# Split products of a decoder trunk on one core: the passes as the outer loop and the groups of columns as the inner one

## The chip, the cores and the metric

The kernel runs on one core of one Trainium2 chip. The metric is the device time of one execution in microseconds (us), the median over the runs shown; lower is better. TensorE's clock has two levels here, 1.2 and 2.4 GHz, and the profile lists the granted one as a share of 2.4 GHz.

## The reference, cut to what matters

One step of a two-layer decoder is computed for a prompt of 1024 tokens and for 8 x 4 sample tokens, all with the same weights; the two sets of rows are handled together as R = 1056 rows of width 1024. What concerns us is the back half, in which every product is a plain linear map of all 1056 rows:

```
y = concatenate([att, glr], -1) @ w_out;  x = x + y                # layer 0 only
x = x + (silu(gate) * up) @ w_down[i],  gate, up = split(rmsnorm(x) @ w_up[i])
gate = sigmoid(rmsnorm(x) @ w_ple_gate[i])
x = x + (p[i] @ w_ple[i]) * gate
```

The feed-forward width is 2816, the per-layer input is 256 wide. Layer 1 has a causal pooling in place of the attention and the recurrence. Everything is float32.

## The kernel before, in words

The first 1405 us of the program (input projection, index scores and selection, attention, recurrence) are not touched. Then the stage `back_half` runs to the end: the output projection (`project_out`), the feed-forward of layer 0 (`ffn(0)`), its input embedding (`ple(0)`), the pooling (`pool`), `ffn(1)`, `ple(1)`, and the final norm (`finish`).

**Data.** Activations are kept turned: features on the 128 partitions, the 1056 rows as columns. A PSUM bank holds 512 float32 columns, so the columns are cut into G = 3 groups of GC = 352, and a result tile of 128 features fills three banks: banks 0 to 2 or banks 3 to 5, in turns (banks 6 and 7 serve the norms).

**Split products.** Each operand is held as a rounded part and the rest (index 0 and 1 of a tile's second dimension, type fp32r): `x_split` (in the code `hs`) for the normed rows, `hidden` for the inner feed-forward rows, `pT_split` for the embedding input, `w_split` (`ws`) and `wp_split` for weights. The product is the sum of three passes: w[0]·x[0], w[0]·x[1] and w[1]·x[0]. The function `three_pass` (line 1864) issues the three passes of **one** group of columns into one bank:

```
def three_pass(pe, out, w, x, g, first, last):
    for i, (a, b) in enumerate(((0, 0), (0, 1), (1, 0))):
        m = pe.matmul(out, w[a], x[b][:, g * GC:(g + 1) * GC], start=first and i == 0, stop=last and i == 2)
    return m
```

It is called in a loop over the three groups, so one tile of weights (128 features in, 128 out) gives nine products, which I call a **unit**. A result tile is a loop over d of units: 8 for the products with `x_split` (72 products), 2 for the products with `hidden` and `pT_split` (18 products). All are at line 1868, each with 352 columns. The callers are `project_out` (line 2156), `up_products` (line 2172, gate and up of the feed-forward), `down_products` (line 2194), and `gate` (line 2223) and `ple_product` (line 2241) of `ple`.

**Waits.** TensorE waits at a result tile (or at a unit, where the activations are only being made: `norm.low`, `mix_low`), and signals at the last product of a result tile (`gate_done`, `up_done`, `down_done`, `o_done`, `pgate_done`, `ple_done`) or of a unit (`hs_free`). None of it is inside a unit. DVE takes the finished three banks (lines 2561, 2571, 2584, 2626) while TensorE works on the other three. SP loads the next weights into `w_raw`, ACT (line 2366) and POOL (line 2495) or DVE (line 2533) split them into `w_split`.

**Addresses.** In SBUF a row of `x_split`, `hidden` or `pT_split` takes 1056 x 4 = 4224 bytes on each partition, which is 33 times 128 bytes, and group g begins 1408 bytes (11 times 128) times g behind it. So a group's first byte lies at an even or an odd multiple of 128 bytes from the tile's start. In `x_split` (2 parts of 8 rows) it is the parity of d + g, the same for both parts, and in `pT_split` (2 parts of 2 rows) likewise; in `hidden`, where the two parts are neighbouring rows, it is the parity of part + g. Weight tiles all begin at multiples of 512 bytes.

Of the kernel before, what the change touches and what calls it, by code (L numbers as in the profile page):

```python
# [12 lines left out]
P = 128  # L13
# [16 lines left out]
KD = D // P  # L30
KF = FF // P
NT = SEQ // P
G, GC = 3, R // 3
# [1827 lines left out]

def three_pass(pe, out, w, x, g, first, last):


    for i, (a, b) in enumerate(((0, 0), (0, 1), (1, 0))):
        m = pe.matmul(out, w[a], x[b][:, g * GC:(g + 1) * GC], start=first and i == 0, stop=last and i == 2)  # L1868
    return m


# [111 lines left out]
def back_half(k, ctx, block):  # L1983


    io, ps, xT = k.io, k.ps, k.xT
# [11 lines left out]
    hs = k.hs  # L1998
    mixT = k.hT
    hidden = k.at("hidden", [P, 2, 2, 2, R], F32R, k.hT_at)  # L2000
    wp_split = k.at("wp_split", [P, 2, 2, D], F32R, k.hT_at)
    pT_split = k.at("pT_split", [P, 2, 2, R], F32R, k.hT_at + 4 * 4 * R)
# [4 lines left out]
    last = k.at("last_rows", [TAIL, D], F32, low_at + 4 * 4 * R)  # L2007
# [35 lines left out]
    def split_index(j):  # L2043
        return j if isinstance(j, int) and j < POOL_AT else j - 1
# [9 lines left out]
    def column_tiles(slot, i, d):  # L2054

        at = d * 2 * P + i * P
        return [ws[:, slot, a, at:at + P] for a in range(2)]
# [97 lines left out]
    def _(pe):  # L2155
        def project_out():
            for n in range(KD):
                s = n % 2
                pe.wait_ge(split_ready, n // 2 + 1)
                if n >= 2:  # L2160
                    pe.wait_ge(o_added, n - 1)
                for d in range(KD):
                    if n == 0:
                        pe.wait_ge(mix_low, d + 1)
                    for g in range(G):
                        m = three_pass(pe, ps[:, 3 * s + g, 0:GC], column_tiles(n // 2 % 2, s, d), [hs[:, a, d, :] for a in range(2)],
                                       g, d == 0, d == KD - 1)
                    if n == KD - 1 and d < KD - 1:
                        m.then_inc(hs_free, 1)
                m.then_inc(o_done, 1)  # L2170

        def up_products(x, index, slot, p, gates, before=None, norm=None):


            pe.wait_ge(split_ready, index + 1)
            for i in range(2):
                if gates and before is not None:
                    pe.wait_ge(drained[x], before - 1 + i)
                elif gates:
                    pe.wait_ge(*((o_added, KD - 1 + i) if x == 0 else (m_added, KD - 1 + i)))  # L2180
                else:
                    pe.wait_ge(gate_taken[x], 2 * p + 1 + i)
                for d in range(KD):
                    if norm is not None and i == 0:
                        pe.wait_ge(norm.low, d + 1)
                    for g in range(G):
                        m = three_pass(pe, ps[:, 3 * i + g, 0:GC], column_tiles(slot, i, d), [hs[:, a, d, :] for a in range(2)], g,
                                       d == 0, d == KD - 1)
                    if d == KD - 1:
                        m.then_inc(gate_done[x] if gates else up_done[x], 1)  # L2190
                    if norm is not None:
                        norm.tensor_hook(pe, i, d)

        def down_products(x, index, slot, p, parity, before):

            pe.wait_ge(split_ready, index + 1)
            pe.wait_ge(hidden_ready[x], 2 * p + 2)
            for d in range(KD):
                pe.wait_ge(drained[x], before + 1 + d)
                for i in range(2):  # L2200
                    at = i * D + d * P
                    w_at = [ws[:, slot, a, at:at + P] for a in range(2)]
                    for g in range(G):
                        m = three_pass(pe, ps[:, 3 * (d % 2) + g, 0:GC], w_at, [hidden[:, parity, i, a, :] for a in range(2)], g,
                                       i == 0, i == 1)
                m.then_inc(down_done[x], 1)

        def ffn(x):
            c0, i0 = WS_FFN[x], split_index(FFN_AT[x])
            up_products(x, i0, c0 % 2, 0, True, norm=ffn_norm[x])  # L2210
            up_products(x, i0 + 1, (c0 + 1) % 2, 0, False)
            for t in range((UP - 1) // 2):
                for e in range(2):
                    p, n, before = 2 * t + e, 2 + 3 * e, 2 + 10 * (2 * t + e)
                    up_products(x, 6 * t + (i0 + n), (c0 + n) % 2, p + 1, True, before)
                    up_products(x, 6 * t + (i0 + n + 1), (c0 + n + 1) % 2, p + 1, False)
                    down_products(x, 6 * t + (i0 + n + 2), (c0 + n + 2) % 2, p, e, before)
            down_products(x, i0 + FFN_BLOCKS - 1, (c0 + FFN_BLOCKS - 1) % 2, UP - 1, 0, 10 * (UP - 1))

        def ple(x):  # L2220
            c0, i0 = WS_PLE[x], split_index(PLE_AT[x])

            def gate(n):
                m, s = n // 2, n % 2
                if n < 2:
                    pe.wait_ge(drained[x], LAST_ADD + KD - 1 + n)
                else:
                    pe.wait_ge(term_taken[x], n - 1)
                pe.wait_ge(split_ready, i0 + 1 if m == 0 else i0 + 3 + m)
                for d in range(KD):  # L2230
                    if n == 0:
                        pe.wait_ge(ple_norm[x].low, d + 1)
                    for g in range(G):
                        mm = three_pass(pe, ps[:, 3 * s + g, 0:GC], column_tiles((c0 + m) % 2, s, d), [hs[:, a, d, :] for a in range(2)],
                                        g, d == 0, d == KD - 1)
                    if d == KD - 1:
                        mm.then_inc(pgate_done[x], 1)
                    if n < 2:
                        ple_norm[x].tensor_hook(pe, n, d)

            def ple_product(n):
                pe.wait_ge(pgate_taken[x], n + 1)
                pe.wait_ge(split_ready, i0 + 3)
                for i in range(2):
                    for g in range(G):
                        m = three_pass(pe, ps[:, 3 * (n % 2) + g, 0:GC], [wp_split[:, a, i, n * P:(n + 1) * P] for a in range(2)],
                                       [pT_split[:, a, i, :] for a in range(2)], g, i == 0, i == 1)
                m.then_inc(ple_done[x], 1)

            for m in range(KD // 2):  # L2250
                for f in (gate, ple_product):
                    for s in range(2):
                        f(2 * m + s)
# [68 lines left out]
        def finish():  # L2322
# [18 lines left out]
            for r in range(3, NT + 1):  # L2341
# [4 lines left out]
                turn(r, range(KD)).then_inc(y_turned, 1)  # L2346

        project_out()
        ffn(0)
        ple(0)  # L2350
# [441 lines left out]
```

## Time and profile before

| | |
|---|---|
| median of 3 runs | 3442.07 us (3440.3 to 3446.72) |
| the profiled execution | 3441.68 us, span 3439.9 us |
| mean granted TensorE clock | 0.930 |
| PE busy in the span | 3122.5 us (91%) |
| products at line 1868 | 11,520 (8064 with `x_split`, 3168 with `hidden`, 288 with `pT_split`) |
| back half | from 1405 us to the end |

How to read it: PE is TensorE's matrix products and PEld its weight loads, which the profile lists as rows of their own beside the products. A product's row lasts longer than the distance to the next one, since products are pipelined; the **pace** (start of one product to start of the next) is therefore taken from the starts of two stretches and the number of products between them, not from the mean duration.

### The profile page before, as it was taken

What the parts mean: (1) busy time and instruction counts of PE and PEld (TensorE: products, weight loads), DVE (VectorE), ACT (ScalarE), POOL (GpSimd) and SP (SyncE); (2) the same over time, 40 slices, a digit from 0 to 9 for tenths busy, and PEclk for the clock granted to TensorE, in tenths of its full rate; (3) what the DMA queues carried; (4) which work ended last, traced back from release to release, by engine and by line L of the source; (5) the groups of instructions that cost most, each with busy time, mean ns of one, the idle gap of its engine ahead of it and who ended that gap; (6) DMA issues with size and microseconds to landing.
All of it is one profiled execution on the core that took longest, in us unless ns stands there. A gap on an engine that the chain in (4) does not pass through costs nothing.

```text
span 3439.9 us, 43267 instructions
## 1 busy us (share of the span) xinstructions
PE 3122.5 (91%) x17932; PEld 2698.0 (78%) x17932; DVE 1756.9 (51%) x2159; ACT 756.9 (22%) x1122; POOL 832.4 (24%) x566
## 2 busy tenths in 40 slices
PE   8779996998768566799999999999999999999998
PEld 4664442675235455699999999999799999999998
DVE  3389988898795665333233232363242233233364
ACT  2311342233136221221110110142121011111131
POOL 4325242435400443112212212221011122122120
PEclk9889997998869777899999999999689999999999
DMA  2531110544400320211111111111011111111111
GB/s 89 145 114 44 63 52 19 150 116 142 143 1 1 130 62 24 85 50 50 37 50 50 50 38 50 50 62 33 27 37 38 50 50 40 47 50 50 38 50 57
DMA packets 151194, 208.79 MB, mean 61 GB/s; under 512 B 18631, under 2 KB 113095, under 8 KB 151005
## 3 DMA queue, kind: packets, MB, share of 16 engines
q1 hardware_dynamic: 135909, 155.67, 13.9%
q0 software_dynamic: 15104, 50.47, 5.0%
q8 instruction: 142, 2.33, 0.3%
q14 instruction: 39, 0.32, 0.0%
HBM read 183.56 MB, written 22.78 MB: 60 GB/s over the span
## 4 chain that ended last, share of the span: by engine, by line
PE 57%; DVE 2%; ACT 0%; DVEq 0%; issue 0%; DMA 0%; ACTq 0%
PE ps L1868 53%; PE ps L2312 1%; PE ps L2260 1%; PE ps L2315 1%; DVE square_total L1917 1%; PE ps L1926 0%; DVE x_split L1903 0%; DVE y_rows L2700 0%; DVE xT L2584 0%; PE ps L1954 0%; DMA w_raw<-in_w_out 0%; PE ps L2319 0%; PE ps L2317 0%; DVEq L1918 0%; ACT exact L1911 0%
## 5 line engine op out<-in xcount | busy, mean ns | idle before, releaser
L1868 PE MATMUL ps<-x_split,w_split 128*128 128x352 f32 x8064 | 1309.6, 323 | 10.6 <-DVE w_split L2533 10.6
L1868 PEld LDWEIGHTS ps<-x_split,w_split 128*128 128x128 f32 x8064 | 1301.7, 189 | 11.5 <-DVE w_split L2533 10.7
L2495 POOL TENSOR_TENSOR w_split<-w_raw,w_split 128x2048 fp32r<-128x2048 f32 x76 | 352.2, 4634 | 1543.7 <-ACT w_split L2366 1543.7
L1868 PE MATMUL ps<-hidden,w_split 128*128 128x352 f32 x3168 | 516.8, 324 | 4.3 <-DVE xT L2584 4.3
L1868 PEld LDWEIGHTS ps<-hidden,w_split 128*128 128x128 f32 x3168 | 513.5, 189 | 4.9 <-DVE xT L2584 4.9
L369 PE MATMUL ps<-w_chunk,hT 128*128 128x512 f32 (+2 forms) x912 | 363.0, 552 | 26.2 <-DMA w_chunk<-in_w_in 26.2
L2584 DVE TENSOR_TENSOR xT<-xT,ps 128x1056 f32<-128x1056 f32 x176 | 220.8, 1254 | 231.5 <-PE ps L1868 228.1
L2366 ACT CAST w_split<-w_raw 128x2048 fp32r<-128x2048 f32 x78 | 148.5, 1904 | 847.9 <-PE ps L1868 844.7
L369 PEld LDWEIGHTS ps<-w_chunk,hT 128*128 128x128 f32 (+1 forms) x912 | 160.9, 192 | 204.7 <-issue 174.3
L2561 DVE TENSOR_TENSOR silu<-ps,rstd 128x1056 f32<-128x1056 f32 x44 | 55.3, 1258 | 415.7 <-PE ps L1868 400.4
L2571 DVE TENSOR_TENSOR exact<-silu,ps 128x1056 f32<-128x1056 f32 x44 | 55.2, 1255 | 354.3 <-PE ps L1868 354.3
L1096 DVE MAX8 best<-xT 128x8 f32<-128x384 f32 (+3 forms) x192 | 165.2, 888 | 12.0 <-issue 4.6
L1099 DVE MATCH_REPLACE8 xT<-best,xT 128x384 f32<-128x384 f32 (+3 forms) x192 | 167.2, 876 | 0.0
L978 PE MATMUL ps<-g_uq,g_uk 128*128 128x128 f32 (+1 forms) x464 | 92.7, 366 | 81.9 <-DVE g_uq L786 81.9
L978 PEld LDWEIGHTS ps<-g_uq,g_uk 128*128 128x128 f32 (+1 forms) x464 | 81.2, 265 | 92.6 <-issue 91.7
L2397 ACT ACTIVATE silu<-silu 128x1056 f32<-128x1056 f32 x44 | 47.9, 1089 | 429.7 <-DVE silu L2561 429.7
L594 PE MATMUL ps<-hT,w_gate_tile 128*128 128x352 f32 x384 | 124.3, 460 | 1.2 <-DMA w_gate_tile<-in_w_in 1.2
L492 POOL TENSOR_TENSOR rope_part<-raw,rope 128x512 f32<-128x512 f32 (+3 forms) x72 | 69.1, 981 | 143.5 <-ACT raw L413 117.1
L1081 POOL TENSOR_TENSOR xT<-xT 128x384 f32<-128x384 f32 (+5 forms) x42 | 70.8, 1686 | 84.7 <-ACT xT L1071 82.3
L594 PEld LDWEIGHTS ps<-hT,w_gate_tile 128*128 128x128 f32 x384 | 68.1, 191 | 28.4 <-issue 1.4
L1687 POOL DMA_INDIRECT gathered<-in_cache_k,slot_row x64 | 62.4, 975 | 107.2 <-PE ps L1738 100.9
L2626 DVE TENSOR_TENSOR exact<-ps,rstd 128x1056 f32<-128x1056 f32 x16 | 20.1, 1258 | 116.5 <-PE ps L1868 99.0
(319 smaller groups left out, 3392.0 us busy)
## 6 DMA issues: line engine op xcount, KB each, us to landing
w_raw<-in_w_up SPq DMA_DIRECT2D x44, 1024.0 KB, 5.1
w_raw<-in_w_down SPq DMA_DIRECT2D x22, 1024.0 KB, 4.9
w_chunk<-in_w_in SPq DMA_DIRECT2D x12, 1024.0 KB, 8.0
w_raw<-in_w_ple_gate SPq DMA_DIRECT2D x8, 1024.0 KB, 5.1
xT<-in_x_turned SPq DMA_DIRECT2D x1, 4224.0 KB
xT<-in_x_turned SPq DMA_DIRECT2D x8, 512.0 KB, 6.2
w_gate_tile<-in_w_in SPq DMA_DIRECT2D x8, 512.0 KB, 4.2
w_raw<-in_w_out SPq DMA_DIRECT2D x4, 1024.0 KB, 6.6
```

The lines of the kernel that those rows point to most:

```text
L369: m = pe.matmul(ps[0:n, j % BANKS, 0:width[c]], hT[:, d, r * P:r * P + n], w[:, i % 2, d, 0:width[c]], start=d == 0, stop=d == KD - 1)
L492: pool.tensor_tensor(part[0:n, a, 0:cols].rearrange("p (h t d) -> p h t d", h=heads, t=2), v, table[:, a, :, :][:, None, :, :].broadcast_t ...
L594: m = pe.matmul(ps[:, b + g, 0:GC], w[:, i % 2, d, :], hT[:, d, g * GC:(g + 1) * GC], start=d == 0, stop=d == KD - 1)
L978: m = pe.matmul(ps[0:n, u % 2, h * P:h * P + n], lhs, rhs, start=True, stop=True)
L1081: pool.tensor_tensor(sc, sc, self.relu[:, u % 2, 0:(i + 1) * P], ALU.add).then_inc(self.summed, 1)
L1096: dve.max(best[:, n], mask_of(k, i))
L1099: dve.match_replace(mask_of(k, i), best[:, n], mask_of(k, i), TAKEN)
L1687: pool.indirect_dma_start(got[:, i % RING, :], None, view, bass.IndirectOffsetOnAxis(ap=k.slot_row[:, a, q:q + 1], axis=0)).then_inc(g_lan ...
L1868: m = pe.matmul(out, w[a], x[b][:, g * GC:(g + 1) * GC], start=first and i == 0, stop=last and i == 2)
L2366: act.copy(dst, raw[:, slot, 0:cols]).then_inc(high_made, 1)
L2495: pool.tensor_tensor(dst, raw[:, slot, 0:cols], high_part.bitcast(F32), ALU.subtract).then_inc(split_ready, 1)
L2584: dve.tensor_tensor(xd, xd, bank_cols(ps, 3 * (d % 2)), ALU.add).then_inc(drained[x], 1)
```

## The change

`three_pass` takes the three banks and loops over the groups inside each pass. In a unit, w[0] is now used by six products in a row and w[1] by three, x[0] is walked over its three groups, then x[1], then x[0] again, and the bank changes from each product to the next. The loop over g at the five callers goes.

```diff
-def three_pass(pe, out, w, x, g, first, last):
+def three_pass(pe, bank, w, x, first, last):
 
 
     for i, (a, b) in enumerate(((0, 0), (0, 1), (1, 0))):
-        m = pe.matmul(out, w[a], x[b][:, g * GC:(g + 1) * GC], start=first and i == 0, stop=last and i == 2)
+        for g in range(G):
+            m = pe.matmul(bank[:, g, 0:GC], w[a], x[b][:, g * GC:(g + 1) * GC], start=first and i == 0, stop=last and i == 2)
     return m
...
-                    for g in range(G):
-                        m = three_pass(pe, ps[:, 3 * i + g, 0:GC], column_tiles(slot, i, d), [hs[:, a, d, :] for a in range(2)], g,
-                                       d == 0, d == KD - 1)
+                    m = three_pass(pe, ps[:, 3 * i:3 * i + G, :], column_tiles(slot, i, d), [hs[:, a, d, :] for a in range(2)],
+                                   d == 0, d == KD - 1)
...
-                    for g in range(G):
-                        m = three_pass(pe, ps[:, 3 * (d % 2) + g, 0:GC], w_at, [hidden[:, parity, i, a, :] for a in range(2)], g,
-                                       i == 0, i == 1)
+                    m = three_pass(pe, ps[:, 3 * (d % 2):3 * (d % 2) + G, :], w_at, [hidden[:, parity, i, a, :] for a in range(2)],
+                                   i == 0, i == 1)
```

The other three callers are changed in the same way. Written as (pass, group), a unit's nine products stood in the order 00 10 20, 01 11 21, 02 12 22, and now stand in the order 00 01 02, 10 11 12, 20 21 22.

On TensorE, the rows of the program around the start of the back half (675 products: 576 of `project_out`, 72 of the first gate tile and three units of the second; then the small products of the norm at lines 1926, 1954 and 1958, which are put between units) stood so before:

```order
L1868 MATMUL ps<-x_split,w_split 128x352 x675
L1926 MATMUL ps<-ones,square_total 128x1 x8
L1926 MATMUL ps<-ones,square_total 32x1
L1868 MATMUL ps<-x_split,w_split 128x352 x18
L1954 MATMUL ps<-ident,rstd_tok 128x128 x8
L1868 MATMUL ps<-x_split,w_split 128x352 x18
L1958 MATMUL ps<-ident,rstd_tok 128x32
```

and so now (the file is a line longer at this place, so 1868 reads 1869):

```order
L1869 MATMUL ps<-x_split,w_split 128x352 x675
L1927 MATMUL ps<-ones,square_total 128x1 x8
L1927 MATMUL ps<-ones,square_total 32x1
L1869 MATMUL ps<-x_split,w_split 128x352 x18
L1955 MATMUL ps<-ident,rstd_tok 128x128 x8
L1869 MATMUL ps<-x_split,w_split 128x352 x18
L1959 MATMUL ps<-ident,rstd_tok 128x32
```

Nothing moves past another instruction: products only change places inside the runs, each within its unit of nine, and every run has its old length.

## Rows read from the trace of the kernel before

**Rows 1.** The page's head, and its chain that ended last by engine.

```profile
span 3439.9 us, 43267 instructions
PE 3122.5 (91%) x17932; PEld 2698.0 (78%) x17932; DVE 1756.9 (51%) x2159; ACT 756.9 (22%) x1122; POOL 832.4 (24%) x566
PE 57%; DVE 2%; ACT 0%; DVEq 0%; issue 0%; DMA 0%; ACTq 0%
```

**Rows 2.** The chain in order of time, back half: start, duration (us), what, count.

```profile
1405.12 109.46 PE ps L1868 x675
...
1526.15 724.81 PE ps L1868 x4500
...
2299.95 94.62 PE ps L1868 x585
...
2544.12 724.81 PE ps L1868 x4500
...
3319.46 88.86 PE ps L1868 x549
```

**Rows 3.** Groups of instructions, line 1868: count, busy us, mean ns, idle before.

```profile
L1868 PE MATMUL ps<-x_split,w_split 128*128 128x352 f32 x8064 | 1309.6, 323 | 10.6 <-DVE w_split L2533 10.6
L1868 PEld LDWEIGHTS ps<-x_split,w_split 128*128 128x128 f32 x8064 | 1301.7, 189 | 11.5 <-DVE w_split L2533 10.7
L1868 PE MATMUL ps<-hidden,w_split 128*128 128x352 f32 x3168 | 516.8, 324 | 4.3 <-DVE xT L2584 4.3
L1868 PEld LDWEIGHTS ps<-hidden,w_split 128*128 128x128 f32 x3168 | 513.5, 189 | 4.9 <-DVE xT L2584 4.9
```

**Rows 4.** By stretch: length, PE, PEld (lower two: line 1868 alone), PEclk, DMA share, GB/s.

```profile
1405.20:1408.90 3.70, 3.70 (x13) 3.70 (x14) 3.70 (x4) 3.70 (x5) 0.00 (x0) 0.50 0.70 228
1687.70:2272.00 584.30, 582.13 (x3602) 581.84 (x3601) 1.00 0.15 48
2612.80:3288.60 675.80, 673.64 (x4178) 673.35 (x4177) 1.00 0.14 47
```

**Rows 5.** TensorE in order of time, two windows at the start of the back half.

```profile
1405.12 1.25 PE L1868 MATMUL ps<-x_split,w_split 128*128 128x352 f32 x3 [10.59 <-DVE w_split L2533]
1405.12 4.18 PE L1868 MATMUL ps<-x_split,w_split 128*128 128x352 f32 x13 [10.59 <-DVE w_split L2533]
```

**Rows 6.** TensorE in order of time, feed-forward of layer 0, then layer 1.

```profile
1548.79 46.24 PE L1868 MATMUL ps<-x_split,w_split 128*128 128x352 f32 x290
1594.86 23.39 PE L1868 MATMUL ps<-hidden,w_split 128*128 128x352 f32 x144
...
1687.74 46.56 PE L1868 MATMUL ps<-x_split,w_split 128*128 128x352 f32 x288
1734.14 23.41 PE L1868 MATMUL ps<-hidden,w_split 128*128 128x352 f32 x144
1757.40 0.48 PE L1868 MATMUL ps<-x_split,w_split 128*128 128x352 f32 x2
...
2566.77 46.24 PE L1868 MATMUL ps<-x_split,w_split 128*128 128x352 f32 x290
2612.84 23.39 PE L1868 MATMUL ps<-hidden,w_split 128*128 128x352 f32 x144
```

**Rows 7.** Line 1868 alone: durations (min/median/max, ns), then who waited for it.

```profile
L1868 PE MATMUL ps<-x_split,w_split x8064: 317/322/660, 1405.1 to 3408.0; 128*128 128x352 f32 x197
...
ACT w_split L2366: 844.7, 42
DVE silu L2561: 400.4, 42
DVE xT L2584: 228.1, 151
```

More of the change, by code:

```diff
@@ L2164, in project_out @@
                         pe.wait_ge(mix_low, d + 1)
-                    for g in range(G):
-                        m = three_pass(pe, ps[:, 3 * s + g, 0:GC], column_tiles(n // 2 % 2, s, d), [hs[:, a, d, :] for a in range(2)],
-                                       g, d == 0, d == KD - 1)
+                    m = three_pass(pe, ps[:, 3 * s:3 * s + G, :], column_tiles(n // 2 % 2, s, d), [hs[:, a, d, :] for a in range(2)],
+                                   d == 0, d == KD - 1)
                     if n == KD - 1 and d < KD - 1:
@@ L2185, in up_products @@
                         pe.wait_ge(norm.low, d + 1)
-                    for g in range(G):
-                        m = three_pass(pe, ps[:, 3 * i + g, 0:GC], column_tiles(slot, i, d), [hs[:, a, d, :] for a in range(2)], g,
-                                       d == 0, d == KD - 1)
+                    m = three_pass(pe, ps[:, 3 * i:3 * i + G, :], column_tiles(slot, i, d), [hs[:, a, d, :] for a in range(2)],
+                                   d == 0, d == KD - 1)
                     if d == KD - 1:
@@ L2202, in down_products @@
                     w_at = [ws[:, slot, a, at:at + P] for a in range(2)]
-                    for g in range(G):
-                        m = three_pass(pe, ps[:, 3 * (d % 2) + g, 0:GC], w_at, [hidden[:, parity, i, a, :] for a in range(2)], g,
-                                       i == 0, i == 1)
+                    m = three_pass(pe, ps[:, 3 * (d % 2):3 * (d % 2) + G, :], w_at, [hidden[:, parity, i, a, :] for a in range(2)],
+                                   i == 0, i == 1)
                 m.then_inc(down_done[x], 1)
@@ L2232, in gate @@
                         pe.wait_ge(ple_norm[x].low, d + 1)
-                    for g in range(G):
-                        mm = three_pass(pe, ps[:, 3 * s + g, 0:GC], column_tiles((c0 + m) % 2, s, d), [hs[:, a, d, :] for a in range(2)],
-                                        g, d == 0, d == KD - 1)
+                    mm = three_pass(pe, ps[:, 3 * s:3 * s + G, :], column_tiles((c0 + m) % 2, s, d), [hs[:, a, d, :] for a in range(2)],
+                                    d == 0, d == KD - 1)
                     if d == KD - 1:
@@ L2244, in ple_product @@
                 for i in range(2):
-                    for g in range(G):
-                        m = three_pass(pe, ps[:, 3 * (n % 2) + g, 0:GC], [wp_split[:, a, i, n * P:(n + 1) * P] for a in range(2)],
-                                       [pT_split[:, a, i, :] for a in range(2)], g, i == 0, i == 1)
+                    m = three_pass(pe, ps[:, 3 * (n % 2):3 * (n % 2) + G, :], [wp_split[:, a, i, n * P:(n + 1) * P] for a in range(2)], [pT_split[:, a, i, :] for a in range(2)],
+                                   i == 0, i == 1)
                 m.then_inc(ple_done[x], 1)
```

## The prediction

> **What bounds the kernel now.** I read the page's head first: TensorE is busy for 91% of the span, and the chain of work that ended last runs for 57% of the span over PE alone [rows 1]. The chain in order of time then shows what that is in the back half: long unbroken runs of line 1868, the split products, the longest 724.81 us of 4500 products without anything else between them, once in each layer [rows 2]. The groups of instructions give the count, 8064 products with `x_split` and 3168 with `hidden`, and beside them exactly as many weight loads [rows 3]; 288 with `pT_split` make 11,520. Nothing else is late: the idle time before these groups is 10.6 and 4.3 us in all, and it is ACT and DVE that wait for the products, not the other way (844.7, 400.4, 228.1 us) [rows 7]. The clock stands at its full level in the two long stretches (PEclk 1.00) [rows 4]. So the time of the back half is the number of products times their pace, and 1 ns of pace is worth 11.5 us, or 0.33%.
>
> The pace itself has to be read with care. At the start of the back half the clock is at the lower level (PEclk 0.50) [rows 4], and there ten more products take 4.18 - 1.25 us [rows 5]: 293 ns each, which is 352 columns at 1.2 columns per ns, so a column a cycle and nothing on top. At the full level the columns alone would take 352 / 2.4 = 146.7 ns. The long run takes 724.81 / 4500 = 161.1 ns [rows 2], so here each product carries **14.4 ns on top**. That is what an order of products could win or lose. And this surcharge is not the same everywhere: from 1548.79 to 1594.86 us, 290 products took 46.07 us, **158.9 ns** each, and in layer 1 the very same (2566.77 to 2612.84) [rows 6]. After the first block with `hidden` the same kind of products runs at (1734.14 - 1687.74) / 288 = **161.1 ns**, and the products with `hidden` at (1757.40 - 1734.14) / 144 = **161.5 ns** [rows 6]. Same shapes, same code, same clock, two paces: so the surcharge depends on how successive products fall behind one another, and not only on what each one is.
>
> **The change, part by part.**
>
> *Number of products and loads: 0.* The change only permutes nine products inside a unit; no product, column, wait or signal is added or removed. Loads are as many as products before [rows 3], although in each group the second pass already uses the weights of the first (3 of 9 products follow one with the same weights). After the change 7 of 9 do. As no load was dropped for the 3, I drop none for the 7.
>
> *Waits and signals: 0.* All sit at units or result tiles; the last product of a unit is the last one as before, and the three banks are handed over together as before. The engines that wait for the products are released at the same place in the count [rows 7]. No queue is passed: no DMA, SP or POOL instruction moves.
>
> *Successive banks.* Before, 3 of 9 products go to another bank than their predecessor; now all 9 do, 6 x 11,520 / 9 = 7680 changes of bank more. The trace has no row for a change of bank alone. From above: the shortest product lasts 317 ns and the median one 322 [rows 7], so half of all products lie within 5 ns, with bank changes among them; at 5 ns each the sum would be +38 us. From below: a change could as well help, at most by what separates the slow from the fast pace, 2.2 ns a product. Nearest to the rows is zero, because both paces, 158.9 and 161.1, have been read in stretches with the same share of bank changes, so bank changes do not make that difference; I take 0 and keep both ends.
>
> *Successive weights.* The 4 x 11,520 / 9 = 5120 additional repeats gain nothing in my sum, for the reason above. The other end is that a repeated load is free of the surcharge: 5120 x 14.4 ns = -74 us. The Trainium skill, in "TensorE: Matmul & The Clock Gate", section "Step-by-step: what each phase is for", says that weights are loaded apart from the product so that one load can serve many products; by that rule the new order would save seven loads in nine, while the trace shows a load for each product also where weights repeat.
>
> *Successive column addresses.* This is the one step for which rows speak. In `x_split`, 3 of 9 products begin at another parity of 128 bytes than their predecessor; in the new order 7 of 9 do. In `hidden` it is 8 of 9 before and 8 of 9 after. So in this respect the `x_split` stream comes to resemble the `hidden` stream, which runs at 161.5 where `x_split` runs at 161.1 [rows 6]. I let the 8352 products with `x_split` and `pT_split` go to 161.5 where they now stand at 161.1. Up to the first block with `hidden` in each layer (576 of the output projection and 4 x 144 in layer 0, 4 x 144 in layer 1, 1728 in all) I take them at the fast pace and leave them there; so (8352 - 1728) x 0.4 ns = **+2.6 us**. If these 1728 lost the fast pace as well, 1728 x 2.6 ns = 4.5 us would come on top.
>
> **Sum.** 3441.68 us (the profiled execution: its span of 3439.9 and 1.8 around it) + 0 + 0 + 0 + 2.6 = 3444.3 us; that execution lies 0.4 us below the median of the runs, so against the median I say **3444.7 us**, which is no change: about 0.2%, 7 us, is what a measurement of this kernel can tell from none.
>
> **Rivals.**
>
> *A. The fast pace holds throughout (faster).* The two paces exist in the same code, and the slow one begins at the first `hidden` block, after which it never leaves until the pooling interrupts the stream. A different order may fall into the fast one and stay. Then 6624 products win 2.2 ns and the 3168 with `hidden` 2.6: -14.6 - 8.2 = -22.8 us, 3419 us. For it: nothing but the order is needed, since weights, clock and shapes are the same at both paces. Against it: the `hidden` stream, whose alternation of addresses does not change, is the one that brought in the slow pace.
>
> *B. Repeated weights come free (faster by much).* -74 us, 3368 us. Against it stand the equal counts of loads and products [rows 3].
>
> *C. Each change of bank costs something (slower).* The place is every product of a unit that formerly followed into the same bank; the price is 7680 times the cost of one change. It decides from 0.9 ns per change (+7 us); at half of the bound, 2.5 ns, it gives +19 us, 3461 us, and at the bound 3480 us. For it: 14.4 ns of surcharge are there and unexplained, and the lower clock, where it is gone, tells only that it is not a fixed delay. Against it: the two paces at the same share of bank changes.
>
> *D. The clock falls.* If TensorE paused at each change of bank long enough to lose the full clock, a product would take 293 ns in place of 161 [rows 2, 5]: +132 ns each, and 1% of all products would cost 15 us. The rows speak against it: with a bank change at every third product the clock reads 1.00 throughout the long stretches [rows 4]. The same page of the Trainium skill, section "A second HAM failure mode: psum-queue depth-cycling", tells of a kernel that cycled through the banks, idled a little between its groups, and had its clock swing between both levels; by that rule this change is a risk, and the trace of before shows no such swing.
>
> *E. The change does not do what it says.* It would be so if the built program kept the old order; the rows of the program on TensorE keep their lengths but come from the new loop, so I give it no chance of its own; its time would be that of no change.
>
> **How the numbers follow.** My forecast 0.48, A 0.24, B 0.04, C 0.22, D 0.02. The forecast's own range is 3436 to 3451, and 0.02 of it lie on either side of no change. Faster: 0.24 + 0.04 + 0.02 = 0.30. Slower: D 0.02, the part of C above 0.9 ns per change 0.20, and 0.02 = 0.24. The rest, 0.46, is no change. The range reaches from A with a few us to spare (3416) to a little over the middle of C (3464); left out are B, D, the upper part of C and what might lie below A, some 0.15 together.
>
> **What would show it.** In the changed kernel's profile: products and weight loads of this line again 8064 and 3168 each (else B); the run of 4500 products in the chain at 724.8 to 727 us (A: 715; C at 2.5 ns: 732); a block of 144 products with `hidden` again 23.26 us from its start to the next, since its addresses alternate as before (if it falls to 22.9, A; if it rises as much as the stretches with `x_split`, C, since both change banks alike, while by my step only `x_split` moves); PEclk 1.00 in the same two stretches (else D). The forecast is wrong if the mean pace moves by more than 0.6 ns either way. My step on addresses is wrong if `x_split` does not come out at the pace of `hidden`.

## The result and the profile after

The changed kernel takes **3452.18 us** (median of 10 runs, 3448.62 to 3458.03) against 3443.23 us of the kernel before (10 runs, 3440.16 to 3449.32): the ratio is **1.0026, 95% interval 1.0017 to 1.0036**, so some 9 us slower. The profiled execution took 3449.98 us, its span is 3448.2 us. One execution of one kernel further down (all groups even, `w_split` moved) took 3467.89 us where its other three took 3415.82 to 3423.28; it is in neither the time nor the ratio given there.

The page of the changed kernel (a product's line is now 1869) has as many instructions as before, and it is the product time with `x_split` that has grown; here are its head and the groups of products and loads:

```profile
span 3448.2 us, 43267 instructions
...
L1869 PE MATMUL ps<-x_split,w_split 128*128 128x352 f32 x8064 | 1322.6, 325 | 10.6 <-DVE w_split L2529 10.6
L1869 PEld LDWEIGHTS ps<-x_split,w_split 128*128 128x128 f32 x8064 | 1314.6, 189 | 11.5 <-DVE w_split L2529 10.7
...
L1869 PE MATMUL ps<-hidden,w_split 128*128 128x352 f32 x3168 | 514.8, 323 | 4.3 <-DVE xT L2580 4.3
L1869 PEld LDWEIGHTS ps<-hidden,w_split 128*128 128x128 f32 x3168 | 511.4, 188 | 4.9 <-DVE xT L2580 4.9
```

As many loads as products again, and idle times as before [rows 3]. With `x_split` the products take 13.0 us more in all; with `hidden` 2.0 us **less**; stretches at a lower clock are in both numbers. The chain of waits in order of time (start, duration, what, count) puts it into the unbroken runs:

```profile
1403.33 111.98 PE ps L1869 x675
...
1528.47 727.40 PE ps L1869 x4500
...
2304.87 95.05 PE ps L1869 x585
...
2552.68 727.40 PE ps L1869 x4500
...
3329.07 89.23 PE ps L1869 x549
```

Against [rows 2] these five runs grow by 2.5, 2.6, 0.4, 2.6 and 0.4 us, 8.5 us together: nearly the whole difference of the medians. Outside them the two profiles differ by amounts that nearly cancel: the back half begins 1.8 us earlier, and what lies between and behind the runs takes 1.6 us more. TensorE in order of time (start, duration, what, count) then gives the paces, start to start:

```profile
1550.71 47.91 PE L1869 MATMUL ps<-x_split,w_split 128*128 128x352 f32 x295
1598.45 23.39 PE L1869 MATMUL ps<-hidden,w_split 128*128 128x352 f32 x144
1621.68 46.73 PE L1869 MATMUL ps<-x_split,w_split 128*128 128x352 f32 x288
1668.25 23.39 PE L1869 MATMUL ps<-hidden,w_split 128*128 128x352 f32 x144
```

Ahead of the first block with `hidden`: (1598.45 - 1550.71) / 295 = **161.8 ns**, where [rows 6] had 158.9. Behind it (1668.25 - 1621.68) / 288 = **161.7 ns**, where it had 161.1. With `hidden` itself (1621.68 - 1598.45) / 144 = **161.3 ns**, against 161.5. The fast pace at the start is gone, the slow one is a little slower, and `hidden` has not lost anything. The stretches of the two long runs (from:to, length, busy and count of PE and PEld, granted clock, DMA share, GB/s; line 1869 alone) are at the full clock, as in [rows 4]:

```profile
1528.50:2255.80 727.30, 727.30 (x4501) 727.30 (x4502) 1.00 0.14 46
2552.70:3280.00 727.30, 727.30 (x4501) 727.30 (x4502) 1.00 0.14 46
```

A smaller difference of the two profiles is in the clock, which falls for some us behind the norms' small products. Behind the first norm 18 products took 3.06 us at a granted clock of 1.00 before and 4.65 us at 0.63 after; behind the norm of layer 1's embedding they took 5.27 us before and 4.64 after. In the changed kernel this happens at all four such places, in the kernel before at one; the profiles of the kernels below have it at two to four places, with either order of the columns. So a share of the new order in it is neither shown nor ruled out.

### The profile page after: what moved, and what is told of

Its sections match the earlier page's. It is cut to its first block, busy times and chain, and to the rows that moved or that the text cites. A ratio compares the mean times of both kernels' runs of the same rounds, so it can differ in the third digit from the quotient of the medians.

```text
span 3448.2 us, 43267 instructions
## 1 busy us (share of the span) xinstructions
PE 3127.5 (91%) x17932; PEld 2703.5 (78%) x17932; DVE 1755.0 (51%) x2159; ACT 757.0 (22%) x1122; POOL 833.1 (24%) x566
## 4 chain that ended last, share of the span: by engine, by line
PE 57%; DVE 2%; ACT 0%; DVEq 0%; issue 0%; DMA 0%; ACTq 0%
PE ps L1869 53%; PE ps L2308 1%; PE ps L2256 1%; PE ps L2311 1%; DVE square_total L1918 1%; DVE x_split L1904 0%; PE ps L1927 0%; DVE y_rows L2696 0%; DVE xT L2580 0%; PE ps L1955 0%; DMA w_raw<-in_w_out 0%; PE ps L2315 0%; PE ps L2313 0%; DVEq L1919 0%; ACT exact L1912 0%
```

## The experiments

The change moves three things at once inside a unit: which **bank** a product goes to, which **weights** it uses, and which **columns** it reads. My theory after the result was that the columns alone do it, through the half of 256 bytes in which a group begins ("addresses"). The rivals were the banks and the weights. Each ratio below is taken against executions of the kernel before that ran beside it; their medians were 3441.88 to 3445.76 us, so kernels are compared by their ratios and their long runs.

**One of the three at a time.** The three kernels share this core; `BY_PASS` is the changed kernel's order of nine, `BY_GROUP` the old one.

```diff
+PASSES = ((0, 0), (0, 1), (1, 0))
+BY_GROUP = [(i, g) for g in range(G) for i in range(3)]
+BY_PASS = [(i, g) for i in range(3) for g in range(G)]
...
-    for i, (a, b) in enumerate(((0, 0), (0, 1), (1, 0))):
-        for g in range(G):
-            m = pe.matmul(bank[:, g, 0:GC], w[a], x[b][:, g * GC:(g + 1) * GC], start=first and i == 0, stop=last and i == 2)
+    for n in range(9):
+        i, g = BY_PASS[n]
+        a = PASSES[BY_GROUP[n][0]][0]
+        b, at = PASSES[BY_GROUP[n][0]][1], BY_GROUP[n][1] * GC
+        m = pe.matmul(bank[:, g, 0:GC], w[a], x[b][:, at:at + GC], start=first and i == 0, stop=last and i == 2)
```

This is the form for the banks; for the columns and for the weights the `BY_PASS` stands in the line of `b, at` or of `a` alone.

> Only the order of the banks is the new one: product n of a unit goes to the bank that it has in the changed kernel, while its weights and its columns are those of the kernel before. (Changed in the computation: a bank gets the products of other columns.) Theory 'addresses' (the surcharge of a product follows from the 128-byte parity at which successive columns begin, and from nothing else that the change moves): as before, 3443 us within 0.1%, x_split at 158.9 and then 161.1 ns, hidden at 161.5. Rival 'banks': the whole loss, +9 us, 3452 us, hidden slowed as well. Rival 'weights': as before.

> Only the order of the columns is the new one; banks and weights go as in the kernel before. (Changed in the computation: a bank gets the products of other columns.) Theory 'addresses': the whole loss, +9 us, 3452 us; x_split at 161.8 ns from its first unit on, hidden unchanged at 161.3 to 161.5. Rivals 'banks' and 'weights': as before, 3443 us.

> Only the order of the weights is the new one: six products with w[0], then three with w[1], while banks and columns go as in the kernel before. (Changed in the computation: some products take the other part of the weights.) Theory 'addresses': as before, 3443 us within 0.1%. Rival 'weights' (a change of weights, or their repetition, sets the surcharge): some of the +9 us, or a gain. Rival 'banks': as before.

| order taken over | time (us) | ratio to before, 95% | run of 4500 products, layer 0 and 1 (us) |
|---|---|---|---|
| banks | 3443.3 | 1.0000 (0.9991 to 1.0008) | 725.80, 724.81 |
| columns | 3452.46 | 1.0025 (1.0016 to 1.0034) | 727.40, 727.40 |
| weights | 3443.06 | 1.0000 (0.9991 to 1.0008) | 724.81, 724.81 |

The order of the columns alone costs what the whole change costs, and its long runs last 727.40 us like those of the changed kernel to the hundredth. The order of the banks and that of the weights cost nothing that could be measured. The chain of the kernel that took over the columns, then of the one with the banks and of the one with the weights:

```profile
1528.19 727.40 PE ps L1875 x4500
...
2552.46 727.40 PE ps L1875 x4500
```

```profile
1522.93 725.80 PE ps L1875 x4500
...
2299.24 93.36 PE ps L1875 x585
...
2545.31 724.81 PE ps L1875 x4500
```

```profile
1525.93 724.81 PE ps L1875 x4500
...
2546.85 724.81 PE ps L1875 x4500
```

In the run with the banks, layer 0 has the slow pace from the first norm on, ahead of any block with `hidden`, as TensorE in order of time shows:

```profile
1523.81 68.96 PE L1875 MATMUL ps<-x_split,w_split 128*128 128x352 f32 x427
1592.61 7.59 PE L1875 MATMUL ps<-hidden,w_split 128*128 128x352 f32 x46
```

That is (1592.61 - 1523.81) / 427 = 161.1 ns. In its embedding blocks the fast pace returns (the run of 585 takes 93.36 us, where [rows 2] have 94.62). Both paces occur there too, and the order of the banks does not decide which one holds.

**What brings in the slow pace.** In the profile of the kernel before, the fast pace ends at the first block with `hidden`, whose two parts lie in neighbouring rows and so begin in different halves. Stored part by part they begin in the same one:

```diff
-                        m = three_pass(pe, ps[:, 3 * (d % 2) + g, 0:GC], w_at, [hidden[:, parity, i, a, :] for a in range(2)], g,
+                        m = three_pass(pe, ps[:, 3 * (d % 2) + g, 0:GC], w_at, [hidden[:, parity, a, i, :] for a in range(2)], g,
...
-                dve.tensor_copy(hidden[:, parity, i, 0, :], exact[:, i, :])
+                dve.tensor_copy(hidden[:, parity, 0, i, :], exact[:, i, :])
...
-                dve.tensor_tensor(hidden[:, parity, i, 1, :], exact[:, i, :], hidden[:, parity, i, 0, :].bitcast(F32),
+                dve.tensor_tensor(hidden[:, parity, 1, i, :], exact[:, i, :], hidden[:, parity, 0, i, :].bitcast(F32),
```

> The kernel before, in its old order, with the rows of the hidden tile stored part by part instead of row by row, so that both parts of a row begin at the same parity of 128 bytes, as they do in x_split; the computation is the same. Theory 'addresses': the products with hidden take the pace of x_split. If the blocks with hidden are what brings in the slow pace, it never comes: 158.9 ns throughout the back half, 6624 x 2.2 + 3168 x 2.6 ns = 23 us less, 3420 us (-0.66%). If the slow pace comes anyway, only hidden goes from 161.5 to 161.1: -1 us, 3442 us. Rivals 'banks' and 'weights': no change, since neither order is touched.

Measured: 3426.74 us (3421.22 to 3444.31), ratio **0.9960 (0.9945 to 0.9975)**, faster than both kernels. The long run is the 715 us that the prediction worked out for a fast pace throughout. Its chain, and TensorE in order of time at the end of layer 1:

```profile
1524.49 715.25 PE ps L1868 x4500
...
2536.52 715.25 PE ps L1868 x4500
```

```profile
2297.67 23.04 PE L1868 MATMUL ps<-x_split,w_split 128*128 128x352 f32 x144
2320.55 5.88 PE L1868 MATMUL ps<-pT_split,wp_split 128*128 128x352 f32 x36
...
3308.33 23.36 PE L1868 MATMUL ps<-x_split,w_split 128*128 128x352 f32 x144
3331.53 5.96 PE L1868 MATMUL ps<-pT_split,wp_split 128*128 128x352 f32 x36
```

The blocks of layer 0's embedding run at (2320.55 - 2297.67) / 144 = 158.9 ns, those of layer 1, the same code, at (3331.53 - 3308.33) / 144 = 161.1. So the slow pace can still come in, at an interruption of the stream by the norm; that fits the wide spread of this kernel's times, though a profile was taken of one execution only.

**The same layout with the new order.** Both edits together, the new loop and the new rows of `hidden`.

> The changed kernel (passes outside, groups inside) with the hidden rows stored part by part; the computation is the reference's. Theory 'addresses': hidden now walks through the parities as x_split does, and all 11,520 products run at 161.8 ns, so +11 us against the kernel before, 3454 us; the layout that helps the old order does not help the new one. Rival (the hidden layout is good by itself, whatever the order): under 3443 us.

Measured: 3454.43 us, ratio 1.0036 (1.0021 to 1.0050), as the theory said; the long runs last 728.57 us, 161.9 ns per product:

```profile
1530.47 728.57 PE ps L1869 x4500
...
2554.45 728.57 PE ps L1869 x4500
```

The layout helped in the old order and not in the new one.

**All groups in one half.** On top of the new rows of `hidden`, in the old order:

```diff
-def three_pass(pe, out, w, x, g, first, last):
+def three_pass(pe, out, w, x, g, first, last, row):
+    at = g * GC
+    if (row + g) % 2 != 0:
+        at += -32 if g else 32
```

with `!= 1` for all odd. The third kernel is the all-even one with 128 bytes reserved ahead of `w_split`, which also moves the tiles reserved behind it, but not `x_split`, `hidden`, `pT_split` or `wp_split`.

> Built on the kernel with the hidden rows stored part by part, old order; every group that begins at an odd multiple of 128 bytes from its tile's start is read 32 columns (128 bytes) off, so that all 11,520 products begin at an even one. (Changed in the computation: those groups are read 32 columns off.) Theory 'steps' (the surcharge comes from changes of parity between successive products): pace below 158.9 ns, and the same as with all groups odd. Theory 'own place' (an odd start is dear by itself): below 158.9 here, over 161 with all groups odd. Against both: 158.9 ns again, if the start does not matter as long as the sequence is one that keeps the fast pace. 1 ns is 11.5 us.

> The same with all 11,520 products beginning at an odd multiple of 128 bytes. (Changed in the computation: the other groups are read 32 columns off.) Theory 'steps': the same pace as with all groups even, below 158.9 ns. Theory 'own place': over 161 ns, 3443 us or more.

> All groups even as in the first of these runs, and the tile w_split moved by 128 bytes in SBUF, so that its weights stand to the columns as in the run with all groups odd; wp_split, whose weights meet pT_split, stays. Theory 'relative' (what counts is where the columns lie against the weights that are loaded beside them): the pace of the all-odd run for x_split and hidden, that of the all-even run for pT_split. Theory 'absolute' (only the columns' own place or their steps count): the all-even pace for all three. If all even and all odd come out alike, this run cannot tell the two apart.

Measured: all even 3439.04 us, ratio 0.9996 (0.9985 to 1.0006); all odd 3416.0 us, 0.9925 (0.9909 to 0.9941); all even with `w_split` moved 3417.03 us (three executions), 0.9923 (0.9905 to 0.9942). The long run of each, one fence for each kernel:

```profile
1525.13 720.25 PE ps L1871 x4500
```

```profile
1523.56 712.76 PE ps L1871 x4500
```

```profile
1525.85 712.76 PE ps L1871 x4500
```

That is 160.06, 158.39 and 158.39 ns per product. Without a single change of half the surcharge does not go away, and the two halves differ, so "steps" falls; all even is dearer than all odd, so "own place", which wanted odd to be dear, falls too. So does "absolute": with the columns unmoved and the weights moved by 128 bytes, the all-even run becomes the all-odd one, to the hundredth of a us. "Relative" is left. It was not put to its last case, columns and weights both in the odd half, where it asks for 160.06 ns again. In the kernel with `w_split` moved, `wp_split` stayed, and TensorE in order of time shows its products where they should be, and something else beside:

```profile
2290.49 6.07 PE L1871 MATMUL ps<-pT_split,wp_split 128*128 128x352 f32 x36
2296.40 22.97 PE L1871 MATMUL ps<-x_split,w_split 128*128 128x352 f32 x144
2319.20 5.92 PE L1871 MATMUL ps<-pT_split,wp_split 128*128 128x352 f32 x36
2324.96 24.15 PE L1871 MATMUL ps<-x_split,w_split 128*128 128x352 f32 x144
2348.95 5.92 PE L1871 MATMUL ps<-pT_split,wp_split 128*128 128x352 f32 x36
```

With `pT_split` (2324.96 - 2319.20) / 36 = 160.0 ns, the even pace. With `x_split` 158.3 ns ahead of such a block, (2319.20 - 2296.40) / 144, and (2348.95 - 2324.96) / 144 = **166.6 ns** behind it: here the stream came out of a block of other products in another pace and stayed there. The block with `pT_split` at 2290.49 us had done no such thing.

**Other distances.** On top of the new rows of `hidden`, both tiles of weights moved by 64, 32 and 96 bytes; then the new order with 64 bytes.

```diff
+    k.sb(ctx, "w_shift", [P, 16])
     ws = k.sb(ctx, "w_split", [P, 2, 2, BLOCK], F32R)
...
-    wp_split = k.at("wp_split", [P, 2, 2, D], F32R, k.hT_at)
+    wp_split = k.at("wp_split", [P, 2, 2, D], F32R, k.hT_at + 64)
```

This is the edit for 64 bytes; `w_shift` has 8 columns for 32 bytes and 24 for 96. As above, the tiles reserved behind `w_split` move with it, and no columns that a product reads.

> The old order with the hidden rows stored part by part (the best version so far), and both tiles of weights moved by 64 bytes in SBUF, the columns left where they are; the computation is the reference's. Theory 'halves' (only the 128-byte half counts in which columns and weights begin): a pace between those seen with all groups even and all odd, 158.3 to 161.1 ns, 3415 to 3445 us. Theory 'lines' (finer pieces than 128 bytes count): a pace that was not seen so far; if the reads of columns and of weights no longer meet, down to the 147 ns that the columns alone take, 3290 us; if they meet more often, over 162 ns, 3455 us or more.

> The same with both tiles of weights moved by 32 bytes. Theory 'halves': the pace of the unmoved version, 158.9 ns and at times 161.1, 3421 to 3444 us. Theory 'lines': a pace of its own, as with 64 bytes; if pieces of 64 bytes are what counts, that of the unmoved version.

> The old order with the hidden rows stored part by part, and both tiles of weights moved by 96 bytes. The computation is the reference's. Theory 'lines' after the runs with 64 bytes (160.0 ns, steady) and 32 bytes (163.3 ns): a pace of its own between 155 and 166 ns, and the same one in nearly all blocks; if the distance to the next 64 bytes decides, 163.3 ns and 3468 us as with 32 bytes. A version worth keeping would be under 158.9 ns and steady, 3421 us or less. Theory 'halves' would ask for 158.3 to 161.1 ns.

> The new order (passes outside) with the hidden rows stored part by part, and both tiles of weights moved by 64 bytes. The computation is the reference's. Theory 'addresses': what the new order costs is no property of the order but of how it meets the places in SBUF; with weights moved, the difference to the old order (161.8 against 158.9 to 161.1 ns unmoved; the old order moved by 64 bytes has 160.0 ns, 3436 us) comes out anew, and can be nothing or a gain. Rival 'order' (walking through the groups in each pass is dear wherever the weights lie): 162 ns or more, 3455 us or more.

| order, weights moved by | time (us) | ratio to before, 95% | long run in layer 0 (us) | per product (ns) |
|---|---|---|---|---|
| old, 0 (from above) | 3426.74 | 0.9960 (0.9945 to 0.9975) | 715.25 | 158.9 |
| old, 32 | 3468.4 | 1.0059 (1.0043 to 1.0075) | 735.22 | 163.4 |
| old, 64 | 3435.7 | 0.9972 (0.9961 to 0.9983) | 720.26 | 160.1 |
| old, 96 | 3435.97 | 0.9977 (0.9969 to 0.9986) | 720.25 | 160.1 |
| new, 0 (from above) | 3454.43 | 1.0036 (1.0021 to 1.0050) | 728.57 | 161.9 |
| new, 64 | 3446.24 | 1.0011 (1.0003 to 1.0020) | 726.91 | 161.5 |

The long run of layer 0 for 32, 64 and 96 bytes in the old order and for 64 in the new one, one fence for each kernel:

```profile
1532.71 735.22 PE ps L1868 x4500
```

```profile
1529.86 720.26 PE ps L1868 x4500
```

```profile
1523.18 720.25 PE ps L1868 x4500
```

```profile
1525.58 726.91 PE ps L1869 x4500
```

32 bytes cost 20 us in the long run of one layer alone, so "halves" falls: pieces finer than 128 bytes count. Only weights were moved here, so these four runs do not tell their distance to the columns from their own place. No distance tried brings the products near the 147 ns of the columns alone, and none beats the unmoved old order, so the hope in "lines" for a layout without the surcharge was not met. The distances between these steps, and a padded layout that puts all groups into the odd half without reading other columns, were not tried. For the new order the answer is mixed: its cost changes with the weights' place, as "addresses" has it, but at both places it is dearer than the old order at the same place (161.9 against 158.9 ns, 161.5 against 160.1), and smaller than the rival "order" wanted (161.5, not 162 or more).

## Why the prediction was right, and where it was not

The measured 9 us lie inside the range, but on the side to which I gave 0.24; the likeliest case was no change, and its bound of 0.2% is just passed. The forecast itself failed by its own signs: 3452.18 us lies above its own range of 3436 to 3451, the long run of 727.40 us is above 727, and the mean pace moved by 8.5 us / 10,809 products = 0.8 ns in the five runs, where 0.6 was the limit. That the whole range holds the result is partly luck: it reaches that far up because of rival C, and the cause is not C.

- **What bounds the kernel** held: 8.5 of the 9 us lie in the pace of the split products, times their number.
- **Products and loads, 0; waits and signals, 0** held: equal counts and unchanged idle times in the profile after.
- **Successive weights, 0** is shown by the run that took over only their order (ratio 1.0000). Rival B is gone: a repeated load gave nothing back. The rule that the prediction cites from the Trainium skill ("TensorE: Matmul & The Clock Gate", section "Step-by-step: what each phase is for"), that one load can serve many products, is about loads that are left out; this program leaves none out.
- **Successive banks, 0** is shown in the same way. Rival C is gone: neither the run with the banks nor `hidden`, which got the same number of bank changes more, lost anything.
- **Successive column addresses** was the right step to look at: the order of the columns alone costs the full 9 us. Its size was wrong at one place, and that is **the step that failed: the 1728 products ahead of the first `hidden` block in each layer, which I took at the fast pace "and leave them there"**. They went from 158.9 to 161.8 ns, 1728 x 2.9 = 5.0 us; the prediction had priced this at 4.5 us and not put it into the sum. The other 6624 went from 161.1 to 161.7, 4.0 us where I had 2.6 (I let them go to the pace of `hidden`, 161.5); `hidden` won 3168 x 0.2 = 0.6 us where I had 0. Together +8.4 us against the measured 9. I had no ground to leave the 1728 at their pace: the fast pace belongs to an order of addresses, and that order was what the change took away.
- **The measure behind that step**, how often successive products begin at another parity, did not hold. With no such change at all the long runs took 160.06 ns (all even) and 158.39 (all odd), where three in nine had 158.9; and in the changed kernel `x_split`, with seven in nine, is slower (161.7) than `hidden`, with eight in nine (161.3). I had named `x_split` not coming out at the pace of `hidden` as the sign that the step is wrong. So it was luck that this count pointed at the right cost; what the runs put in its place is the order of the columns together with the place of the weights, and a rule that gives the pace from these two stays open.
- **Rival A** did not come with this change, but a fast pace throughout exists: with `hidden` stored in the way of `x_split` the fast pace holds through both feed-forwards, 715.25 us for the run that the prediction put at 715.
- **Rival D**: the clock reads 1.00 through both long runs although the bank changes at every product. The section "A second HAM failure mode: psum-queue depth-cycling" of the same page of the Trainium skill, which the prediction cites, is about a kernel that idles between its groups; it does not bear on this stream, in which TensorE is busy for 727.30 of 727.30 us.

## What to carry to other kernels

Where a stream of products runs without gaps, read its pace stretch by stretch, start to start; two paces for the same shape at the same clock say that the order and the places of the operands in SBUF are worth a test before any loop is turned round. Turning the loop so that weights repeat gained nothing here (ratio 1.0000), where the program still issues a load for each product. Test such a change by moving one of its orders (banks, weights, columns) at a time: it costs one kernel each, and here it settled which order costs, though not why.

## What the runs showed that I had not expected

Moving the two tiles of weights by 32 bytes, and no column that a product reads, took the products of the long runs from 158.9 to 163.4 ns; moving `w_split` by 128 bytes took them from 160.06 to 158.39. So in these fp32r products the pace depends on where the weights lie in SBUF, and, as far as the runs with 128 bytes go, on where the columns lie against them. The Trainium skill, "TensorE: Matmul & The Clock Gate", section "Step-by-step: what each phase is for", says that columns and weights have SBUF read ports of their own and that loading the next weights takes no read bandwidth from the running product; these runs do not fit that, by 1.7 and 4.5 ns in 160, and the measurement decides. That the two reads get in each other's way is what the runs suggest; no row shows such a meeting. How pieces of SBUF would be shared between them, and why the surcharge over the columns' 146.7 ns is 12 to 20 ns, stays open. So does the memory of the stream: the same products kept 158.3 or 166.6 ns, 158.9 or 161.1, according to what had gone before.
